# 392 products behind the last stage that read backwards, or hold columns with a step

## The chip, the cores and the metric

The kernel runs on one core of a Trainium2 chip. The time is that of the device for one execution, in microseconds (us). TensorE (PE in the profile) does the matrix products; each product is a load of a held 128x128 tile (PEld rows, LDWEIGHTS) and a stream of the other operand through it (PE rows, MATMUL) that adds into a bank of PSUM. VectorE (DVE), ScalarE (ACT), GpSimd (POOL) and the queue of SyncE (SP) do the rest.

## The reference

The reference is two stacks of four layers each over one sequence of 256 rows of 1024 numbers. The first stack has a gated feed-forward block, a mixer (spatial gating, dilated attention, forgetting attention, spatial gating) with an attention over 256 memory rows, and a second feed-forward block in each layer. The second stack has a mixer (compressed and windowed attention, stick-breaking attention, a convolution, block attention) and a squared-ReLU block in each layer. The last of all is the block

```
hm = _rms_norm(x, mlp_norm[i])
x = x + jnp.square(jax.nn.relu(hm @ mlp_w_up[i])) @ mlp_w_down[i]
```

with a width of 1024, a hidden width of 4096, and x as the result.

## The kernel before

One program runs the layers one after another as stages, and each engine has its own instruction list, written out by hand with semaphores between them. Weights come through a ring of eight slots, `ring`, of two rows of 512 columns each. ScalarE rounds each slot into `ring_hi` (the type float32r) and VectorE puts the remainder into `ring_lo`. The activations stand transposed as `act_hi` and `act_lo` (8 tiles of 256 columns), the hidden ones as `hid_hi` and `hid_lo` (32 tiles of 256). A float32 product is made of three float32r products: hi by hi, hi by lo and lo by hi.

There are two forms. In `hi_products` and `lo_product` (L797, L798, L801) an activation tile of 128 columns is held and 512 columns of the ring stream. In `turned_half` (L898 to L900) 128 columns of the ring are held and 256 columns of activations stream. Every operand of these is read forwards with neighbouring columns. Transposes (L776) go through the same engine as float32 tiles of 128 columns, into the two banks `T[0]` and `T[1]`. The convolution (L1308) is done in plain float32, with a window that moves by one column from tap to tap. The column sums of the convolution's norm (L1343) hold 128 columns for a stream of a single one.

`ring_hi` begins at a multiple of 1024 bytes within each partition. `act_hi` begins 64 bytes below one, and `hid_hi` follows it:

```
top[0] = -(-top[0] // 1024) * 1024 - 64
act_hi = sb("act_hi", [P, KT, SEQ], F32R)
```

The last stage is an `mlp` stage: `up_down` and in it `down`, whose last product is the last thing that PE does. VectorE then adds the result to `x` (L2163), half by half of the rows, and SP sends each half out and waits until it has landed.

Of the kernel before, what the change touches and what calls it, by code (L numbers as in the profile page):

```python
# [14 lines left out]
P = 128  # L15
SEQ = 256
# [4 lines left out]
HALF = 512  # L21
RING = 8
# [111 lines left out]
def build(nc, a, out, stages):  # L134
    with ExitStack() as ctx:
# [7 lines left out]
        def sb(name, shape, dt=F32, over=None, skip=0):  # L143

            size = int(np.prod(shape[1:])) * 4
            if over is None:
                at = top[0]
                top[0] += -(-size // 32) * 32
            else:
                at = where[over] + skip  # L150
            where[name] = at
            return nc.alloc_sbuf_tensor_at(name + "_sb", shape, dt, offset=at)
# [4 lines left out]
        ring_hi = sb("ring_hi", [P, RING, 2, HALF], F32R)  # L157
# [6 lines left out]
        act_hi = sb("act_hi", [P, KT, SEQ], F32R)  # L164
        act_lo = sb("act_lo", [P, KT, SEQ], F32R)
        hid_hi = sb("hid_hi", [P, 32, SEQ], F32R)
# [76 lines left out]
        def C(name):  # L243
            for t, w in ((con, WHERE), (con_1, WHERE_1), (con_2, WHERE_2)):
                if name in w:
                    at, n = w[name]
                    return t[:, at:at + n]

        ident = C("ident")
        upto, from_on, ones = C("upto"), C("from_on"), C("ones")  # L250
# [10 lines left out]
        T = [ctx.enter_context(nc.psum_tensor(f"T{b}", [P, HALF], F32)) for b in range(2)]  # L261
# [166 lines left out]
        def early_out(kind):  # L428
            return sum(what == "out" and TT - 1 in ts for what, _, ts, *_ in DEAL[kind])
# [28 lines left out]
        def widths_of(kind):  # L458
            if kind in FUSED_CHUNKS:
                return [sum(w for _, w in pieces) for pieces in FUSED_CHUNKS[kind]]  # L460
            return [w for _, w in chunks_of(2 * MEMW if kind == "mem_kv" else WIDTH[kind])]
# [300 lines left out]
        def _(pe):  # L762
            c = Counts()
            mm = nc.tensor.matmul
# [93 lines left out]
            def linear(lhs, width, start=2, after={}):  # L858

                n, g = c["unit"], c["g"]  # L860
                full = width // HALF
                widths = [w for _, w in chunks_of(width)]
                if start:
                    opening(n, g)
                pairs = (full - start) // 2
                if pairs > 1:
                    with pe.Fori(0, pairs) as i:
                        for d in (start, start + 1):
                            chunk(lhs, d % 2, HALF, n + d * CHUNK_UNITS, g + max(d - 1, 0) + 2 * i, RING, i)
                for d in range(start + (2 * pairs if pairs > 1 else 0), len(widths)):  # L870
                    chunk(lhs, d % 2, widths[d], n + d * CHUNK_UNITS, g + max(d - 1, 0))
                    if d in after:
                        after[d]()
                c["unit"] = n + len(widths) * CHUNK_UNITS
                c["g"] = g + len(widths)
# [522 lines left out]
            for kind, *arg in stages:  # L1398
                if kind == "mem_kv":
                    pe.wait_ge(memn_ready, c.up("memn"))  # L1400
                    linear(MEM_PAIR, 2 * MEMW, start=0)
                elif kind == "ffn":
                    up_down(FF1 // SEQ, True, FF1 // P)
                elif kind == "mlp":
                    up_down(FF2 // HALF, False, FF2 // P)
                elif kind in FUSED_CHUNKS:
                    fused(kind)
                elif kind == "conv":
                    conv()


        @block.scalar
# [1519 lines left out]
```

## Time and profile before

| | |
|---|---|
| median of the runs | 3305.53 us (two runs, 3302.63 and 3308.42) |
| the profiled execution, its own time | 3309.33 us |
| its span in the profile | 3307.6 us |
| PE busy with products | 3186.0 us, 96% of the span |
| granted TensorE clock, mean | 0.991 of full speed |

The span is what the profile covers, from the first to the last instruction; the execution's own time is 1.7 us more. In the rows, a product's duration reaches to its modelled end, which lies inside the next products: what a product costs in a dense stream is the distance from its start to the next one's start, called its spacing below.

### The profile page before, as it was taken

How to read it: one execution, taken by the hardware profiler on the slowest of the kernel's cores; microseconds unless marked ns; L12 is line 12 of the kernel's file. 1: busy time of each engine (PE TensorE's matmuls, PEld its weight loads, DVE VectorE, ACT ScalarE, POOL GpSimd, SP SyncE). 2: the span in 40 equal slices, each digit the busy share in tenths (PEclk: the TensorE clock that was granted, in tenths of full speed). 3: DMA queues.
4: the chain of work that ended last, by engine and by line, in shares of the span. 5: the costliest groups of instructions: out<-in, count | busy, mean ns of one | idle time of the engine just before them, and what ended most of it. 6: DMA issues, size and time to landing. Idle time of an engine off the chain costs nothing.

```text
span 3307.6 us, 52167 instructions
## 1 busy us (share of the span) xinstructions
PE 3186.0 (96%) x19661; PEld 2812.4 (85%) x19661; DVE 1952.7 (59%) x2911; ACT 1628.1 (49%) x2426; POOL 136.2 (4%) x230
## 2 busy tenths in 40 slices
PE   7999999999999999999999999999999999999999
PEld 6977989977898977897987897879788888987797
DVE  4656556565555554655556656566566558655663
ACT  5445545445444435544445444555354446545552
POOL 1000000000000000000000101000000000001000
PEclk9999999998999999999999999999999999999999
DMA  6654656552555543565654554425554550555364
GB/s 222 193 176 131 203 182 193 185 160 88 171 190 188 183 160 115 159 191 172 197 187 160 175 190 156 147 97 194 165 165 138 195 183 31 200 192 165 108 212 153
DMA packets 413280, 551.71 MB, mean 167 GB/s; under 512 B 33952, under 2 KB 263520, under 8 KB 413104
## 3 DMA queue, kind: packets, MB, share of 16 engines
q1 hardware_dynamic: 409248, 536.10, 50.3%
q0 software_dynamic: 2864, 10.38, 1.0%
q10 hardware_dynamic: 992, 2.84, 0.2%
q8 instruction: 115, 1.88, 0.2%
q14 instruction: 61, 0.50, 0.0%
HBM read 548.15 MB, written 1.05 MB: 166 GB/s over the span
## 4 chain that ended last, share of the span: by engine, by line
PE 86%; DVE 9%; ACT 3%; issue 1%; DMA 0%; POOL 0%; SPq 0%; DVEq 0%; ACTq 0%
PE G L797 15%; PE G L801 15%; PE G L798 15%; PE G L898 11%; PE G L899 11%; PE G L900 11%; DVE ring_lo_sb L1978 4%; PE T L776 2%; PE S L1001 1%; PE O L1029 1%; DVE act_hi_sb L1992 1%; ACT ring_hi_sb L1439 1%; DVE act_lo_sb L2002 1%; DVE work_sb L2182 0%; PE G L1308 0%
## 5 line engine op out<-in xcount | busy, mean ns | idle before, releaser
L1978 DVE TENSOR_TENSOR ring_lo_sb<-ring_sb,ring_hi_sb 128x1024 fp32r<-128x1024 f32 (+1 forms) x1028 | 1221.5, 1208 | 594.9 <-ACT ring_hi_sb L1439 576.2
L1439 ACT ACTIVATE ring_hi_sb<-ring_sb 128x1024 fp32r<-128x1024 f32 (+1 forms) x1028 | 1057.4, 1044 | 658.2 <-DMA ring_sb<-ffn_w_down 212.5
L898 PE MATMUL G<-act_hi_sb,ring_hi_sb 128*128 128x256 f32 x3136 | 876.5, 280 | 3.1 <-DVE ring_lo_sb L1978 3.1
L900 PE MATMUL G<-act_hi_sb,ring_lo_sb 128*128 128x256 f32 x3136 | 873.9, 279 | 0.0
L899 PE MATMUL G<-act_lo_sb,ring_hi_sb 128*128 128x256 f32 x3136 | 873.9, 279 | 0.0
L900 PEld LDWEIGHTS G<-act_hi_sb,ring_lo_sb 128*128 128x128 f32 x3136 | 593.7, 189 | 0.0
L898 PEld LDWEIGHTS G<-act_hi_sb,ring_hi_sb 128*128 128x128 f32 x3136 | 590.2, 188 | 3.4 <-issue 3.3
L899 PEld LDWEIGHTS G<-act_lo_sb,ring_hi_sb 128*128 128x128 f32 x3136 | 589.4, 188 | 0.0
L797 PE MATMUL G<-ring_hi_sb,hid_hi_sb 128*128 128x512 f32 x1456 | 575.6, 395 | 10.0 <-DVE hid_hi_sb L2011 6.6
L798 PE MATMUL G<-ring_lo_sb,hid_hi_sb 128*128 128x512 f32 x1456 | 574.9, 395 | 0.0
L801 PE MATMUL G<-ring_hi_sb,hid_lo_sb 128*128 128x512 f32 x1248 | 489.9, 393 | 0.0
L797 PE MATMUL G<-ring_hi_sb,act_hi_sb 128*128 128x512 f32 (+2 forms) x960 | 384.5, 401 | 35.8 <-DVE ring_lo_sb L1978 22.8
L798 PE MATMUL G<-ring_lo_sb,act_hi_sb 128*128 128x512 f32 (+2 forms) x960 | 369.3, 385 | 0.0
L797 PEld LDWEIGHTS G<-ring_hi_sb,hid_hi_sb 128*128 128x128 f32 x1456 | 275.3, 189 | 73.6 <-DVE hid_hi_sb L2011 8.3
L801 PE MATMUL G<-ring_hi_sb,act_lo_sb 128*128 128x512 f32 (+2 forms) x960 | 324.0, 381 | 7.7 <-DVE act_lo_sb L2002 7.7
L2051 DVE TENSOR_TENSOR work_sb<-G,work_sb 128x256 f32<-128x256 f32 (+1 forms) x240 | 117.0, 492 | 356.2 <-ACT work_sb L1490 356.2
L798 PEld LDWEIGHTS G<-ring_lo_sb,hid_hi_sb 128*128 128x128 f32 x1456 | 275.7, 189 | 59.6
L1490 ACT ACTIVATE work_sb<-G 128x256 f32<-128x256 f32 (+1 forms) x120 | 52.8, 440 | 499.7 <-PE G L900 404.1
L801 PEld LDWEIGHTS G<-ring_hi_sb,hid_lo_sb 128*128 128x128 f32 x1248 | 234.6, 188 | 48.8
L797 PEld LDWEIGHTS G<-ring_hi_sb,act_hi_sb 128*128 128x128 f32 x960 | 184.5, 192 | 95.9 <-DVE ring_lo_sb L1978 35.2
L801 PEld LDWEIGHTS G<-ring_hi_sb,act_lo_sb 128*128 128x128 f32 x960 | 180.2, 189 | 47.3 <-issue 12.7
L798 PEld LDWEIGHTS G<-ring_lo_sb,act_hi_sb 128*128 128x128 f32 x960 | 184.7, 192 | 31.9
(274 smaller groups left out, 2544.3 us busy)
## 6 DMA issues: line engine op xcount, KB each, us to landing
ring_sb<-ffn_w_gate_up SPq DMA_DIRECT2D x704, 256.0 KB, 3.9
ring_sb<-ffn_w_down SPq DMA_DIRECT2D x352, 256.0 KB, 3.8
ring_sb<-mlp_w_up SPq DMA_DIRECT2D x256, 256.0 KB, 3.8
ring_sb<-mlp_w_down SPq DMA_DIRECT2D x256, 256.0 KB, 3.7
ring_sb<-a_w_in SPq DMA_DIRECT2D x48, 256.0 KB, 4.2
ring_sb<-sb_w_in SPq DMA_DIRECT2D x48, 256.0 KB, 4.1
ring_sb<-moba_w_in SPq DMA_DIRECT2D x48, 256.0 KB, 4.0
ring_sb<-w_mem_kv SPq DMA_DIRECT2D x32, 256.0 KB, 4.0
```

Source lines behind the costliest of these rows:

```text
L776: last = nc.tensor.transpose(bank[0:m, at:at + P], src, ident)
L797: mm(dst, lhs[0][:, kt, ts], ring_hi[:, slot, k, 0:w], start=start, stop=False)
L798: mm(dst, lhs[0][:, kt, ts], ring_lo[:, slot, k, 0:w], start=False, stop=False)
L801: return mm(dst, lhs[1][:, kt, ts], ring_hi[:, slot, k, 0:w], start=False, stop=stop)
L898: mm(dst, hi, act_hi[:, kt, :], start=(kt == 0 and f == 0), stop=False, skip_group_check=True)
L899: mm(dst, hi, act_lo[:, kt, :], start=False, stop=False, skip_group_check=True)
L900: last = mm(dst, lo, act_hi[:, kt, :], start=False, stop=(kt == KT - 1), skip_group_check=True)
L1001: last = mm(S[:, t, 0:w], q, keys, start=(t == 0), stop=True, skip_group_check=True)
L1439: fn(ring_hi[:, s_, :, 0:w], ring[:, s_, :, 0:w], ACT.Copy).then_inc(hi_ready, 1)
L1490: fn(gated[:, par, 1, 0:w], G[:, 1, par, 0:w], f).then_inc(gated_ready, 1)
L1978: v.tensor_tensor(ring_lo[:, s_, :, 0:w], ring[:, s_, :, 0:w], ring_hi[:, s_, :, 0:w], ALU.subtract).then_inc(lo_ready, 1)
L2051: v.tensor_tensor(hid[:, par, t, 0:w], G[:, t, par, lo:lo + w], gated[:, par, t, 0:w], ALU.mult).then_inc(g_taken[t], 1)
```

## The change

Behind the last stage PE gets 28 blocks of products, with no semaphore before, among or behind them. Nothing reads what they write. Each block adds into `T[0]` and ends with one float32 transpose of a constant tile. A block is either 12 products that hold 128 columns of `act_hi` and stream 512 columns of a ring slot, or 16 products that hold 128 columns of a ring slot and stream 256 columns of `hid_hi`. The stream may begin 0, 16, 32 or 48 columns (0 to 192 bytes) later than a tile's start; where `back` is set, the stream is read from its last column to its first and is written so as well; a step of 2 or 4 takes the held columns from every second or fourth column.

| stream | step of the held columns | starts | products of 512 | products of 256 |
|---|---|---|---|---|
| backwards | 1 | 4 | 48 | 64 |
| backwards | 2 | 4 | 48 | 64 |
| forwards | 2 | 4 | 48 | 64 |
| backwards | 4 | 1 | 12 | 16 |
| forwards | 4 | 1 | 12 | 16 |

```diff
                 elif kind == "conv":
                     conv()
 
+            def read_orders():
+
+                def block_of(n_mm, lhs, rhs, back):
+                    for j in range(n_mm):
+                        m = rhs(j)
+                        dst = T[0][:, 0:m.shape[1]]
+                        if back:
+                            m, dst = m[:, ::-1], dst[:, ::-1]
+                        mm(dst, lhs(j), m, start=(j == 0), stop=True, skip_group_check=True)
+                    nc.tensor.transpose(T[0][:, 0:P], from_on, ident)
+
+                a_flat = act_hi[:, :, :].rearrange("p k n -> p (k n)")
+                h_flat = hid_hi[:, :, :].rearrange("p k n -> p (k n)")
+
+                def acts(step, off=0):
+                    return lambda j: a_flat[:, 2 * P * (j % 4) + off:2 * P * (j % 4) + off + step * P:step]
+
+                def weights(step):
+                    return lambda j: ring_hi[:, j % RING, 0, 0:step * P:step]
+
+                def units(off):
+                    return lambda j: ring_hi[:, j % RING, :, :].rearrange("p k n -> p (k n)")[:, off:off + HALF]
+
+                def rows(off):
+                    return lambda j: h_flat[:, SEQ * j + off:SEQ * j + off + SEQ]
+                for back, step in ((True, 1), (True, 2), (False, 2)):
+                    for off in (0, 16, 32, 48):
+                        block_of(12, acts(step), units(off), back)
+                        block_of(16, weights(step), rows(off), back)
+                for back in (True, False):
+                    block_of(12, acts(4), units(0), back)
+                    block_of(16, weights(4), rows(0), back)
+            read_orders()
+
 
```

On PE, at the end of its list, the new rows stand between the last product of the last stage and the branch that leaves the list (a product's names are the bank written, the streamed operand and the held one; `con_sb` holds the constants):

```order
 L798 MATMUL G<-ring_lo_sb,hid_hi_sb 128x512
 L801 MATMUL G<-ring_hi_sb,hid_lo_sb 128x512
+L1419 MATMUL T<-ring_hi_sb,act_hi_sb 128x512 x12
+L1420 MATMUL T<-con_sb 128x128
+L1419 MATMUL T<-hid_hi_sb,ring_hi_sb 128x256 x16
+L1420 MATMUL T<-con_sb 128x128
```

The four added rows stand there fourteen times; nothing was there before, and the lists of the other engines are the same but for their line numbers.

## Rows read from the trace of the kernel before

**Rows 1.** The page: its first line, busy time by engine, and the chain that ended last.

```profile
span 3307.6 us, 52167 instructions
...
PE 3186.0 (96%) x19661; PEld 2812.4 (85%) x19661; DVE 1952.7 (59%) x2911; ACT 1628.1 (49%) x2426; POOL 136.2 (4%) x230
...
PE 86%; DVE 9%; ACT 3%; issue 1%; DMA 0%; POOL 0%; SPq 0%; DVEq 0%; ACTq 0%
```

**Rows 2.** Timeline of the end: start, duration in us, engine, line, what.

```profile
3302.71 0.39 PE L798 MATMUL G<-ring_lo_sb,hid_hi_sb 128*128 128x512 f32 x1
...
3302.94 0.40 PE L801 MATMUL G<-ring_hi_sb,hid_lo_sb 128*128 128x512 f32 x1
3303.37 1.23 DVE L2163 TENSOR_TENSOR x_sb<-G,x_sb 128x1024 f32<-128x1024 f32 x1 [7.02 <-PE G L801]
3304.62 0.34 SPq L687 DMA_DIRECT2D out<-x_sb  x1
```

**Rows 3.** PE in four dense stretches: length, busy time (products), granted clock, DMA.

```profile
60.30:150.70 90.40, 90.40 (x769) 1.00 0.59 183
352.40:439.40 87.00, 87.00 (x770) 1.00 0.62 192
150.80:223.40 72.60, 72.60 (x314) 1.00 0.56 186
3215.30:3302.90 87.60, 87.60 (x385) 1.00 0.50 165
```

**Rows 4.** Timeline of PE around a group of four transposes.

```profile
3160.30 0.28 PE L900 MATMUL G<-act_hi_sb,ring_lo_sb 128*128 128x256 f32 x1
3160.42 0.60 PE L776 MATMUL T<-con_sb,work_sb 128*128 128x128 f32 x4
3160.78 0.37 PE L898 MATMUL G<-act_hi_sb,ring_hi_sb 128*128 128x256 f32 x1
3160.98 0.28 PE L899 MATMUL G<-act_lo_sb,ring_hi_sb 128*128 128x256 f32 x1
3161.10 0.28 PE L900 MATMUL G<-act_hi_sb,ring_lo_sb 128*128 128x256 f32 x1
```

**Rows 5.** Timeline of L1343: twelve loads for one-column streams, merged into one row.

```profile
2787.66 1.42 PEld L1343 LDWEIGHTS T<-con_sb,work_sb 128*128 128x128 f32 x12
```

**Rows 6.** Line 1308: count, duration in ns (least, median, most), first and last start.

```profile
L1308 PE MATMUL S<-conv_in_sb,diags_sb x42: 377/378/380, 2735.9 to 2744.8; 128*128 128x256 f32 x42
```

**Rows 7.** Line 1343: its loads, in the same columns.

```profile
L1343 PEld LDWEIGHTS T<-con_sb,work_sb x32: 187/192/192, 2787.7 to 2800.7; 128*128 128x128 f32 x32
```

## The prediction

> **What bounds the kernel now.** I read the page first, then the chain, then the end of the timeline, and last the spacing of products in dense stretches. The page shows PE busy for 3186.0 of 3307.6 us, and the chain runs through PE for 86% of the span [rows 1]: whatever is put on PE in order comes out as time, unless it lies where PE would have waited. So the question is what lies behind PE's last product. It starts at 3302.94; 0.23 us later, at 3303.17, PE could start another [rows 2]. VectorE adds the last half of the result from 3303.37 for 1.23 us, SP sends it at 3304.62, and the span ends at 3307.6, when it has landed and the program has closed [rows 1, 2]. From 3303.17 on PE has 4.4 us in which it is idle anyway. That is the whole cover of the change: added work of tens of microseconds sticks out of it by all but these 4.4 us.
>
> **What is added, and what is not.** The added products wait for nothing, and nobody waits for them: they write `T[0]`, which no engine reads any more, while VectorE's last addition reads another bank. No other engine's list changes, and no DMA is added to a queue. The output's landing goes on under the new products and is no longer last; what is last is PE's own end, and then the closing of the program. Of that closing the rows give only a bound: from the issue of the output, 3304.62 plus 0.34, to the end of the span are 2.6 us, which hold the landing too [rows 1, 2]. I take 0.5 us for PE's last drain and the closing, between 0.2 and 1. So the span grows by the added PE time less 3.9 us (3307.6 less 3303.17 less 0.5).
>
> **The plain price of the products.** The counts are 168 products of 512 columns, 224 of 256, and 28 transposes. Four stretches hold only such products. Their spacing is the length divided by the count less one, since the product before reaches into each window. L898 to L900 with 256 columns take 90.40/768 = 0.118 us in one stretch and 87.00/769 = 0.113 in another; the 512-column lines take 72.60/313 = 0.232 and 87.60/384 = 0.228, all at a granted clock of 1.00 [rows 3]. Two stretches of the same code thus differ by some 4%, so there are two paces. Around a group of transposes I see which one follows: after it the spacing of 256-column products is 0.12 [rows 4], the slower pace. Each added block begins behind a transpose and is only 12 or 16 products long, so I take the slower values: 168 x 0.232 = 39.0 us and 224 x 0.118 = 26.4 us. The faster ones would give 38.3 and 25.3. For the transposes: from the start of the L900 ahead of the group to the start of the L899 behind it are 0.68 us, of which two products take 0.24, so four transposes cost 0.44, or 0.11 each [rows 4]. A lone one might cost a little more, since its neighbours change on both sides; 28 x 0.11 = 3.1 us. The plain sum is 68.5 us (66.7 at the faster pace).
>
> **Held columns with a step.** No PE row of this kernel holds columns with a step, so I bound it. Where the stream is a single column, twelve loads of 128 neighbouring columns take 1.42 us, the last of them 0.19, so a load follows a load every (1.42 - 0.19)/11 = 0.112 us [rows 5, 7]. This says two things. A 256-column product at 0.113 to 0.118 is already as short as its load allows, so any lengthening of the load shows at once there. A 512-column product at 0.232 has 0.12 us of slack. The lower end is that the step is free. The upper end is that the load grows with the step, to 0.224 at two and 0.448 at four. Between them I go by the nearest row: the stream itself reads 512 columns, that is 2048 bytes of a partition, in 0.228 us [rows 3], so the memory passes 1024 bytes in 0.114. A step of two makes the load span 1024 bytes, for which 0.114 is enough, so I price it at nothing. A step of four spans 2048 bytes, so the load takes 0.228: for 32 products of 256 columns that is 32 x (0.228 - 0.118) = 3.5 us, and the 24 of 512 columns still hide it. Here the Trainium skill has a rule, in "SBUF — State Buffer", section "Door 1: The DMA port swizzle", the note on cachelines: the memory is read in lines of 16 bytes, full speed needs at least two hits in each line, and yet it calls a stride of four fp32 free. By its first half the sum is the one here (two columns of a line at a step of two, one at four); by its second the 3.5 us fall away. No row here can decide between them.
>
> **Streams that run backwards.** No row shows one either. The same columns are read and written, only in descending order. At the lower end that is free, or better: the load's 0.112 is a floor for 256 columns, and twice that for 512, which would put the plain sum at 168 x 0.224 + 224 x 0.112 + 3.1 = 65.8 us. At the upper end each column is a separate access at half the pace. The float32 windows of the convolution show such a half pace, 256 columns in (2744.8 - 2735.9)/41 = 0.217 us [rows 6]. That would add once more the time of all 252 backward products, 108 x 0.232 + 144 x 0.118 = 42.0 us. The convolution speaks for the lower end in one respect: its window starts one column later with each tap, and its shortest and longest duration are still 377 and 380 ns [rows 6], so an odd start costs nothing there. I take the lower end, at the plain price.
>
> **The starts.** In every float32r row the streamed and the held operand stand 64 bytes apart, or that and a multiple of 512; the new ones stand at -64, 0, 64, 128, 192 and 256. The two paces of rows 3 differ without any such change, and their 4% is the only measure that I have; a tenth, 6.5 us, is my bound for it, and I take none.
>
> **The sum.** 68.5 + 3.5 = 72.0 us of PE time, less 3.9, is 68.1 us. The profiled execution took 3309.33 us and would take 3377.4. It stands 3.8 us above the median of the runs, 3305.53, from which the forecast is 3373.6, rounded to 3374, or 2.1% more. About 2% (66.1 us) is what a measurement of this kernel can tell from no change. That line is crossed when PE's addition reaches 70.0 us.
>
> **Rivals.** First, the other side: order and step are both free, since a load of 2048 bytes is as quick as one of 512 and the bank takes columns in either order. Then PE's addition is 66.7 to 68.5 us and the time 3368.3 to 3370.1, at most 1.95% more. For it speaks that nothing in the trace is slowed by an odd start; against it, that loads have no slack at 256 columns. It decides up to 70.0 us, that is, up to 1.5 us of cost in all for step and order.
>
> Second, loads grow with the step: 128 products of 256 columns at a step of two go to 0.224 (13.6 us), 32 at four to 0.448 (10.6) and 24 of 512 at four to 0.448 (5.2). PE's addition is 97.9 us, the time 3399.5. For it: a load is already at half the stream's pace per column, so it may be bound by something else than the memory. Against it: bytes passed would then be a quarter of what the stream passes.
>
> Third, backward streams go at half pace: 42.0 us on top of 72.0, less the 1.7 us of step-four loads that they would hide, is 112.3, and the time 3413.9. For it speaks that a half pace exists [rows 6]; against it, that only the direction changes. The Trainium skill's "PSUM — Partial Sum Buffer", section "Specifications (TRN2)", says that PSUM has 8-byte lines and that a pattern which is not contiguous slows products a lot. Whether a descending one counts as contiguous it doesn't say, and no run here shows it.
>
> **How the numbers follow.** The forecast with costs of 1.5 to 15 us for step, order and starts (3371.6 to 3385) has 0.41; the first rival 0.28; the second 0.12; the third 0.17; something longer still 0.02. Slower by over 2% is then 0.72, of which I give 0.02 to the line next to it, so 0.70; within 2% has 0.29; faster would need the other stages to change, 0.01. The range runs from the first rival's lower end and the floor of 65.8 us, 3367, to the third rival, 3416. Backward streams that cost more than a half pace, or with growing loads on top, lie outside it.
>
> **What would show it.** In the profile after, the first stages are unchanged and the added rows begin near 3303.2, end near 3375, and nothing but the closing follows. Spacing tells each step: 0.118 and 0.232 in the blocks with a step of one or two in either direction, 0.228 for 256 columns at a step of four. Backward blocks near 0.24 and 0.46 show the third rival; 0.224 at a step of two shows the second; spacings that change with the start alone show what I priced at nothing. The prediction is wrong if blocks differ that I hold equal, or if PE waits for its instructions among them.

## The result, and the profile after

The changed kernel took 3374.95 us in the median of two runs (3364.45 and 3385.46), against 3305.53 before. The ratio is 1.0207, with a 95% interval from 1.0164 to 1.0251. Five more rounds in another set of runs (the experiment that repeats the change) gave 3375.66 against 3301.64, a ratio of 1.0215 from 1.0198 to 1.0232. So the change costs 69 to 74 us, some 2.1%; the forecast was 3374, that is 68.1 us more. The two runs of the changed kernel lie 21 us apart, so that the median meets the forecast to 1 us is luck; the rows below are the better check.

The profiled execution is the quicker of the two: 3364.45 us, with a span of 3362.7. These are the page's first line and the busy time by engine [rows 1]:

```profile
span 3362.7 us, 53007 instructions
...
PE 3245.0 (96%) x20081; PEld 2866.6 (85%) x20081; DVE 1952.7 (58%) x2911; ACT 1628.3 (48%) x2426; POOL 137.1 (4%) x230
```

PE has 420 records more, 392 products and 28 transposes, and the other engines have what they had. The end of the timeline answers to [rows 2] (start, duration, engine, line, what):

```profile
3289.02 0.39 PE L801 MATMUL G<-ring_hi_sb,hid_lo_sb 128*128 128x512 f32 x1
...
3289.45 1.23 DVE L2197 TENSOR_TENSOR x_sb<-G,x_sb 128x1024 f32<-128x1024 f32 x1 [7.02 <-PE G L801]
3290.71 0.34 SPq L687 DMA_DIRECT2D out<-x_sb  x1
```

The first added product starts at 3289.25, 0.23 us behind the last old one, with no wait. VectorE's addition and the output go on beneath the added products, and PE does not wait for them. Now the added rows themselves, as PE's timeline merges them; here are the first pair of blocks (backwards, step 1), a pair with backward streams and a step of 2, one forwards with a step of 2, and the last four blocks, which have a step of 4:

```profile
3289.25 2.96 PE L1419 MATMUL T<-ring_hi_sb,act_hi_sb 128*128 128x512 f32 x12
...
3292.08 2.13 PE L1419 MATMUL T<-hid_hi_sb,ring_hi_sb 128*128 128x256 f32 x16
...
3308.88 3.05 PE L1419 MATMUL T<-ring_hi_sb,act_hi_sb 128*128 128x512 f32 x12
...
3311.80 2.14 PE L1419 MATMUL T<-hid_hi_sb,ring_hi_sb 128*128 128x256 f32 x16
...
3328.61 3.05 PE L1419 MATMUL T<-ring_hi_sb,act_hi_sb 128*128 128x512 f32 x12
...
3331.52 2.17 PE L1419 MATMUL T<-hid_hi_sb,ring_hi_sb 128*128 128x256 f32 x16
...
3348.39 3.17 PE L1419 MATMUL T<-ring_hi_sb,act_hi_sb 128*128 128x512 f32 x12
...
3351.42 3.99 PE L1419 MATMUL T<-hid_hi_sb,ring_hi_sb 128*128 128x256 f32 x16
...
3355.27 3.21 PE L1419 MATMUL T<-ring_hi_sb,act_hi_sb 128*128 128x512 f32 x12
...
3358.35 4.02 PE L1419 MATMUL T<-hid_hi_sb,ring_hi_sb 128*128 128x256 f32 x16
3362.20 0.27 PE L1420 MATMUL T<-con_sb 128*128 128x128 f32 x1
```

A merged row runs from its first product's start to the modelled end of its last, so it is a little longer than the block costs; rows of equal count can be compared directly. Sixteen products of 256 columns take 2.13 to 2.20 us (the 2.20 is in a row not shown) whether the stream runs backwards or forwards and whether the step is one or two, and 3.99 and 4.02 at a step of four. Twelve of 512 columns go from 2.96 to 3.05 up to 3.17 and 3.21. The whole added part runs from 3289.25 to the last transpose at 3362.20, 72.95 us at a granted clock of 1.00, and 0.5 us later the span ends.

One thing is not as in the profile before: the old work ended 14 us earlier, since its first added product could start at 3289.25 and not at 3303.17. The windows of [rows 3] show where. In each of the eight feed-forward stages there is a loop stretch of 768 products L898 to L900. Here are two of these eight:

```profile
60.00:147.00 87.00, 87.00 (x771) 1.00 0.61 191
347.80:438.30 90.50, 90.50 (x771) 1.00 0.60 187
```

The first stretch took 90.4 us in the profile before and takes 87.0 here; the second took 87.0 and takes 90.5. It is the same code at the same granted clock of 1.00. Of the eight stretches five were slow before and two are slow after, which makes some 10 of the 14 us; the rest lies in the other stages. In the repeat below the old work ends at 3301.51, so the early end belongs to this execution and not to the change. It is why the span grew by 55.1 us only, while the medians differ by 69.

### The profile page after: what moved, and what is told of

Its sections match the earlier page's. It is cut to its first block, busy times and chain, and to the rows that moved or that the text cites. A ratio compares the mean times of both kernels' runs of the same rounds, so it can differ in the third digit from the quotient of the medians.

```text
span 3362.7 us, 53007 instructions
## 1 busy us (share of the span) xinstructions
PE 3245.0 (96%) x20081; PEld 2866.6 (85%) x20081; DVE 1952.7 (58%) x2911; ACT 1628.3 (48%) x2426; POOL 137.1 (4%) x230
## 4 chain that ended last, share of the span: by engine, by line
PE 87%; DVE 8%; ACT 3%; issue 1%; POOL 0%; DMA 0%; SPq 0%; DVEq 0%; ACTq 0%
PE G L797 15%; PE G L801 15%; PE G L798 15%; PE G L898 11%; PE G L900 11%; PE G L899 11%; DVE ring_lo_sb L2012 3%; PE T L776 2%; PE T L1419 2%; PE S L1001 1%; PE O L1029 1%; DVE act_hi_sb L2026 1%; ACT ring_hi_sb L1473 1%; DVE act_lo_sb L2036 1%; DVE work_sb L2216 0%
## 5 line engine op out<-in xcount | busy, mean ns | idle before, releaser
L898 PE MATMUL G<-act_hi_sb,ring_hi_sb 128*128 128x256 f32 x3136 | 872.6, 278 | 3.1 <-DVE ring_lo_sb L2012 3.1
L900 PE MATMUL G<-act_hi_sb,ring_lo_sb 128*128 128x256 f32 x3136 | 869.8, 277 | 0.0
L898 PEld LDWEIGHTS G<-act_hi_sb,ring_hi_sb 128*128 128x128 f32 x3136 | 588.9, 188 | 3.4 <-issue 3.3
L900 PEld LDWEIGHTS G<-act_hi_sb,ring_lo_sb 128*128 128x128 f32 x3136 | 591.6, 189 | 0.0
```

What stands on the lines that cost most here:

```text
L898: mm(dst, hi, act_hi[:, kt, :], start=(kt == 0 and f == 0), stop=False, skip_group_check=True)
L900: last = mm(dst, lo, act_hi[:, kt, :], start=False, stop=(kt == KT - 1), skip_group_check=True)
```

## The experiments

**All streams forwards, all steps one.** Everything else stays.

```diff
-for back, step in ((True, 1), (True, 2), (False, 2)):
+for back, step in ((False, 1), (False, 1), (False, 1)):
...
-for back in (True, False):
-    block_of(12, acts(4), units(0), back)
-    block_of(16, weights(4), rows(0), back)
+for back in (False, False):
+    block_of(12, acts(1), units(0), back)
+    block_of(16, weights(1), rows(0), back)
```

> All 28 blocks run forwards and hold neighbouring columns; counts, lengths and starts are those of the change. In the profile of the change the added rows run from 3289.25 to 3362.2 us, 73.0 us. Theory A (order and a step of two are free, only a step of four costs, about 3.8 us): the added part takes 69 us here, backward and forward blocks have the same spacings (0.233 and 0.119), and the four last blocks fall to those of the others. Rival B (the steps of two and the backward streams cost some per cent each, hidden in the spread): the added part takes 66 to 67 us, at the faster pace of 0.228 and 0.113.

Measured: 3364.72 us against 3297.69, a ratio of 1.0202 from 1.0184 to 1.022. That is 67 us; by the times alone this kernel cannot be told from the change. Three blocks of PE's timeline, all with a start of 0, and then PE in windows: three groups of eight blocks, and the last four:

```profile
3304.98 2.08 PE L1419 MATMUL T<-hid_hi_sb,ring_hi_sb 128*128 128x256 f32 x16
...
3363.68 2.13 PE L1419 MATMUL T<-hid_hi_sb,ring_hi_sb 128*128 128x256 f32 x16
...
3368.55 2.08 PE L1419 MATMUL T<-hid_hi_sb,ring_hi_sb 128*128 128x256 f32 x16
```

```profile
3302.21:3321.68 19.47, 19.47 (x121) 1.00 0.07 28
3321.68:3341.22 19.54, 19.54 (x124) 1.00 0.00 1
3341.22:3360.81 19.59, 19.59 (x123) 1.00 0.00 0
3360.81:3370.46 9.65, 9.65 (x62) 1.00 0.01 2
```

The added part is 3370.46 - 3302.21 = 68.25 us, 4.7 less than in the change. The last four blocks make 4.2 of it (9.65 us, in the change 13.81 from 3348.39 to 3362.20). The 24 blocks ahead of them differ by 0.5 us over 336 products, and no group hides a cost of another: the change's three groups (backwards; backwards with a step of two; forwards with a step of two) take 19.63, 19.73 and 19.78 us from start to start, each 0.2 us more than here. So order and a step of two cost next to nothing, and the step of four costs all but that. Rival B's 66 to 67 us did not come. Blocks that are alike in everything, as the three shown, still take 2.08 or 2.13 us.

**The set twice.** `read_orders()` is called two times.

> The whole set of blocks stands twice. Theory A (the added part is bound by PE alone and hides nothing but the 4 us at the end): PE's addition is 2 x 73 = 146 us and the time about 142 us over the kernel before, ratio 1.043. Rival B (part of the measured difference is not the added part but a different pace of the stages ahead of it, which differed by 14 us between the two profiles): the added part is still 146 us in the profile, but the start of the first added row moves by up to some 15 us between executions, and the runs of one kernel spread by as much.

Measured: 3442.71 us against 3297.69, ratio 1.0443 from 1.0426 to 1.046, that is 145 us more. In its timeline the added part goes from the first of these rows to the last:

```profile
3291.82 2.96 PE L1419 MATMUL T<-ring_hi_sb,act_hi_sb 128*128 128x512 f32 x12
...
3437.84 0.27 PE L1420 MATMUL T<-con_sb 128*128 128x128 f32 x1
```

These are 146.0 us, twice 73.0. The second set costs as much as the first; PE alone bounds both. Theory A's ratio of 1.043 lies inside the interval. Of rival B the fixed 146 us are borne out, and the moving start by the profiles (3291.82 here, 3289.25 and 3302.21 above); the four times of this run lie within 4 us of each other.

**Held columns with other steps.** Seven pairs of forward blocks.

```diff
+def wide(step):
+    return lambda j: ring_hi[:, j % RING, :, :].rearrange("p k n -> p (k n)")[:, 0:step * P:step]
+for step in (1, 2, 3, 4, 5, 6, 8):
+    block_of(12, acts(step), units(0), False)
+    block_of(16, wide(step), rows(0), False)
```

> Seven pairs of forward blocks with held columns at a step of 1, 2, 3, 4, 5, 6 and 8. Theory A (what counts is the bytes that a load spans, at the stream's pace of 1024 bytes in 0.114 us): spacing of 256-column products 0.118, 0.118, 0.171, 0.228, 0.285, 0.342, 0.456. Rival B (a fixed price per held column as soon as two neighbours no longer share a piece of memory): 0.118, 0.118, up to 0.233 at three, and 0.233 at four, five, six and eight alike. Rival C (the load grows with the step, 0.112 each): 0.118, 0.224 at two; the change's own profile already speaks against it with 0.119 at two.

The sixteen-product rows, by step from one to eight:

```profile
3296.35 2.08 PE L1419 MATMUL T<-hid_hi_sb,ring_hi_sb 128*128 128x256 f32 x16
...
3301.21 2.18 PE L1419 MATMUL T<-hid_hi_sb,ring_hi_sb 128*128 128x256 f32 x16
...
3306.26 3.04 PE L1419 MATMUL T<-hid_hi_sb,ring_hi_sb 128*128 128x256 f32 x16
...
3312.25 4.02 PE L1419 MATMUL T<-hid_hi_sb,ring_hi_sb 128*128 128x256 f32 x16
...
3319.22 3.92 PE L1419 MATMUL T<-hid_hi_sb,ring_hi_sb 128*128 128x256 f32 x16
...
3326.04 3.88 PE L1419 MATMUL T<-hid_hi_sb,ring_hi_sb 128*128 128x256 f32 x16
...
3332.95 4.14 PE L1419 MATMUL T<-hid_hi_sb,ring_hi_sb 128*128 128x256 f32 x16
```

Up to four, theory A and the rows agree (3.04 at three, 4.02 at four). Beyond four they part: by bytes spanned a step of eight would take 16 x 0.456 + 0.26, that is 7.6 us, and it takes 4.14; here 0.26 is what a row is longer than sixteen spacings (2.08 less 16 x 0.1135 at a step of one). The price stops growing where each held column lies four columns or more from the next. So it is not the span. Theory A falls; rival B gives the level of 0.23 from four on and left the value at three open. What fits all seven is a piece of four columns, 16 bytes: 128 columns at a step of three lie in 96 pieces, from four on in 128, and (3.04 - 0.26)/16 = 0.174 and (4.02 - 0.26)/16 = 0.235 us are 1.8 ns for each piece. The 64 pieces of a step of two would take 0.117 by that, hardly more than the load's own 0.112 us [rows 5].

That it is the load that grows can be read from the loads themselves, here at a step of one and of four (count, busy us, mean ns of one):

```profile
L1419 PEld LDWEIGHTS T<-hid_hi_sb,ring_hi_sb 128*128 128x128 f32 x16 | 1.9, 188 | 0.1
...
L1419 PEld LDWEIGHTS T<-hid_hi_sb,ring_hi_sb 128*128 128x128 f32 x16 | 3.8, 331 | 0.1
```

At two they take 195 ns, at three 261, at eight 339, all at a granted clock of 1.00.

The Trainium skill's "SBUF — State Buffer", section "Door 1: The DMA port swizzle", has such pieces: lines of 16 bytes, in which two hits are needed for full speed. For held columns this run agrees: a step of two takes two columns of each line and its row is 2.18, a step of four takes one and its row is 4.02. The other half of that note, which calls a step of four fp32 free, does not hold here.

**Streams and banks with gaps, and the two halves of running backwards.** Streams at steps one to four; a bank written in pairs with a gap of a pair; then blocks that only read backwards, and blocks that only write backwards.

```diff
+def far_units(step):
+    return lambda j: a_flat[:, 512 * (j % 2):512 * (j % 2) + step * SEQ:step]
+...
+for step in (1, 2, 3, 4):
+    block_of(16, weights(1), far_units(step), False)
+for j in range(16):
+    pairs(j)
+...
+for read, write in ((True, False), (False, True)):
+    turned(12, acts(1), units(0), read, write)
+    turned(16, weights(1), rows(0), read, write)
```

> Streams of 256 columns that are read with a step of 1, 2, 3 and 4, then 256 columns written as pairs with a gap of a pair between them, then blocks that only read backwards and only write backwards. Theory A (bytes spanned by the stream, at 1024 bytes in 0.114 us): 0.118, 0.228, 0.342, 0.456. Rival B (a fixed price per piece of memory, two columns of a piece still at full pace): 0.118 at two, and at four the double, 0.22 to 0.24, or more. Writing in pairs with gaps: 0.118 if a gap behind a pair is free, 0.22 or more if any gap slows the bank. Reading or writing backwards alone: 0.118 and 0.233 if neither costs; if one of them costs and the other hides it, one of the two blocks would show more than both together.

The rows in this order (L1419 the streams with a step, L1440 the pairs, L1447 the halves):

```profile
3293.81 2.00 PE L1419 MATMUL T<-act_hi_sb,ring_hi_sb 128*128 128x256 f32 x16
3295.68 3.92 PE L1419 MATMUL T<-act_hi_sb,ring_hi_sb 128*128 128x256 f32 x16
3299.47 3.87 PE L1419 MATMUL T<-act_hi_sb,ring_hi_sb 128*128 128x256 f32 x16
3303.20 3.98 PE L1419 MATMUL T<-act_hi_sb,ring_hi_sb 128*128 128x256 f32 x16
3307.05 2.08 PE L1440 MATMUL T<-hid_hi_sb,ring_hi_sb 128*128 128x256 f32 x16
3308.99 3.05 PE L1447 MATMUL T<-ring_hi_sb,act_hi_sb 128*128 128x512 f32 x12
3311.90 2.13 PE L1447 MATMUL T<-hid_hi_sb,ring_hi_sb 128*128 128x256 f32 x16
3313.90 3.00 PE L1447 MATMUL T<-ring_hi_sb,act_hi_sb 128*128 128x512 f32 x12
3316.77 2.08 PE L1447 MATMUL T<-hid_hi_sb,ring_hi_sb 128*128 128x256 f32 x16
```

A stream is dearer than a held tile: already a step of two halves its pace, and three and four cost no more than two. The loads of these blocks stay at 0.21 us or less, so it is the stream. Neither theory had all of that: A had the 0.228 at two but a growth up to 0.456, B full pace at two. Gaps behind each pair in the bank cost nothing. Reading backwards costs at most 0.05 us in a block, which is no more than blocks that are alike differ by, and writing backwards nothing: the change's backward blocks hide no cost under another.

**Where the streams start.** Forward blocks with starts from 0 to 256 columns.

```diff
+for off in (0, 1, 2, 3, 4, 8, 12, 16, 32, 64, 128, 256):
+    block_of(16, weights(1), rows(off), False)
+for off in (0, 1, 2, 4, 16, 64, 128, 256):
+    block_of(12, acts(1), units(off), False)
```

> Forward blocks with neighbouring held columns, whose streams start 0, 1, 2, 3, 4, 8, 12, 16, 32, 64, 128 and 256 columns behind a tile's start (256-column products), and 0, 1, 2, 4, 16, 64, 128 and 256 (512-column products). Theory A (the plain blocks showed 0.114 and 0.229 at a start of 0, and 0.118 to 0.120 and 0.231 to 0.235 at 16, 32 and 48, because the distance of the streamed to the held columns decides): starts of 64 and more columns, 256 bytes, repeat the value of 0, and those between have 0.117 to 0.120. Rival B (the pace is left over from what stood before the block, the start does nothing): the values vary without order, and 64, 128 and 256 differ from 0.

Some of the rows of 256 columns, for starts of 1, 64 and 128:

```profile
3291.91 2.21 PE L1419 MATMUL T<-hid_hi_sb,ring_hi_sb 128*128 128x256 f32 x16
...
3308.10 2.08 PE L1419 MATMUL T<-hid_hi_sb,ring_hi_sb 128*128 128x256 f32 x16
...
3310.05 2.13 PE L1419 MATMUL T<-hid_hi_sb,ring_hi_sb 128*128 128x256 f32 x16
```

The eleven rows that follow a transpose lie between 2.08 and 2.21; the start of 0 stands first here, behind a product, and takes 2.00. The blocks of 512 columns lie between 3.00 and 3.08. 64 columns give 2.08, but 128 and 256 give 2.13, so the distance alone doesn't set it and theory A falls in that part. An odd start of one column is the dearest. This run is not conclusive on more than the size of the effect: 0.13 us in a block of sixteen at most, of which the 0.05 between blocks of the plain set that are alike need not come from the start.

**What sets the two paces.** Runs of 48 products as in `turned_half`, each behind something else.

```diff
+for _ in range(2):
+    for n in (1, 2, 3, 4):
+        turns(n)
+        like_stage()
+    for n in (512, 384, 256):
+        wide_one(n)
+        like_stage()
+    for n in (384, 256):
+        turns(1)
+        wide_one(n)
+        like_stage()
```

> Runs of 48 products as the stages have them (128 columns of the ring held, 256 of the activations streamed), each behind something else: one, two, three and four transposes, a product of 512, 384 or 256 columns, and a transpose with a product of 384 or 256 behind it; the whole list twice. Theory A (the two paces of 0.1135 and 0.118 are set by what stands just ahead of a run and then stay): every run has one of the two paces from its second or third product to its end, and the second list repeats the first, run by run. Rival B (the pace is drawn anew each time): the second list differs from the first. Rival C (it is the operands): all runs have one pace.

Windows over the runs behind two and behind three transposes, in the first list and in the second (length, busy time, clock):

```profile
3310.11:3315.84 5.73, 5.73 (x51) 1.00 0.00 0
3316.09:3321.64 5.55, 5.55 (x51) 1.00 0.01 3
3361.80:3367.54 5.74, 5.74 (x51) 1.00 0.00 0
3367.79:3373.33 5.54, 5.54 (x52) 1.00 0.00 0
```

Behind two transposes the 48 products take 5.73 and 5.74 us, behind three 5.55 and 5.54. Behind a lone product of 256 columns the pace was the slow one too (5.66 us, not shown), behind all else, a transpose followed by that same product included, the fast one (5.45 to 5.55), and the second list repeated the first. So in code without waits, at the same clock, what stands ahead sets the pace, and the operands are the same throughout: rivals B and C fall here. Whether it is the kind of instruction ahead or the moment at which the run begins, this list does not tell apart.

**The change once more.** No edit; five rounds.

> The changed kernel once more, in five rounds. Theory A: PE's addition is 73.0 us again, to 0.2 us, whatever the start of it, and the difference of the medians is 73 less 4, 69 us, ratio 1.021, since the pace of the eight loop stretches varies alike in both kernels. Rival B (the longer program puts the loop stretches into another pace): the mean number of slow stretches differs between the kernels and the ratio lies outside 1.0195 to 1.0225.

Measured: the ratio of 1.0215 given above. The first and the last added row of the profile:

```profile
3301.51 2.96 PE L1419 MATMUL T<-ring_hi_sb,act_hi_sb 128*128 128x512 f32 x12
...
3374.47 0.27 PE L1420 MATMUL T<-con_sb 128*128 128x128 f32 x1
```

These are 72.96 us, in a span of 3375.0; three of the eight loop stretches were slow. Theory A holds for the addition, which is the same to 0.01 us at a start that lay 12 us later. The ratio lies inside rival B's bounds; the medians differ by 74 us, more than theory A's 69, but the interval goes from 65 to 77.

**A product ahead of each loop.** Since a product of 512 columns was followed by the fast pace both times, the kernel before got one, into the bank `S`, ahead of the eight loops; a second variant got one of 384 columns.

```diff
                 pairs = (n_chunks - 3) // 2
+                if paired:
+                    mm(S[:, :, :].rearrange("p t n -> p (t n)")[:, 0:512], act_hi[:, 0, 0:P],
+                       act_hi[:, 0:2, :].rearrange("p k n -> p (k n)")[:, 0:512], start=True, stop=True, skip_group_check=True)
                 with pe.Fori(0, pairs) as i:
```

> The kernel before, with one product of 512 columns into the bank S ahead of the loop of each of the eight feed-forward stages, which nobody reads. Theory A (what stands just ahead of a run sets its pace, and a product of 512 columns sets the fast one, as it did in both lists of the run on paces): all eight loop stretches of 768 products run at 0.1135 us, where before about three of eight ran at 0.118; a slow one costs 3.4 us more, the added products cost 8 x 0.24 = 1.9 us, so the time falls by some 8 us, ratio 0.9975, and the spread between executions shrinks. Rival B (the pace is drawn by the moment at which the loop begins, whatever stands ahead): two to four stretches are slow again and the ratio is 1.000 to 1.001.

> The same with a product of 384 columns, which also set the fast pace both times but ran for 0.18 us. Theory A: all eight stretches fast, ratio 0.997. Rival B: as without it, ratio 1.000 to 1.001.

Measured: with 512 columns 3299.43 us against 3297.68, ratio 1.0004 from 0.9994 to 1.0013; with 384 columns 3305.04, ratio 1.0019 from 1.0007 to 1.003. The profiled execution of the first, its quickest at 3291.28 us, did have all eight stretches at 87.0 us; that of the second had four slow ones, here one of them:

```profile
1059.30:1149.60 90.30, 90.30 (x768) 1.00 0.60 187
```

Theory A falls for 384 columns by these rows. For 512 one profile agrees and the times don't: no gain came out. What draws the pace inside the stages stays open, and so does what the other eleven executions looked like. Neither variant beats the kernel before; the second is 0.2% slower.

**Streams in pieces.** Pairs and fours of neighbouring columns with gaps.

```diff
+def streamed(every, first, n):
+    return lambda j: h_flat[:, 1024 * (j % 4):1024 * (j % 4) + 1024] \
+        .rearrange("p (x e) -> p x e", e=every)[:, 0:SEQ // n, first:first + n]
...
+for every, first, n in ((4, 0, 2), (8, 0, 2), (8, 3, 2), (8, 0, 4), (8, 2, 4), (8, 1, 2)):
+    flat(16, weights(1), streamed(every, first, n))
```

> Streams of 256 columns that are read in pieces of neighbours with gaps: pairs of each four columns, pairs of each eight that begin at column 0, at column 3, fours of each eight that begin at column 0 and at column 2, pairs of each eight that begin at column 1. Streams with a step of two, three and four all took 0.23 us. Theory A (memory is read in lines of four columns and each line costs 0.9 us per 512): pairs touch as many lines as a step of two does, so 0.23; fours on a line 0.114, fours that straddle two lines 0.23. Rival B (two neighbouring columns are read at once and a lone one costs as much as two): all pairs run at 0.114 to 0.12, perhaps but for those that begin at an odd column (3 and 1), and fours too.

```profile
3291.75 3.84 PE L1446 MATMUL T<-hid_hi_sb,ring_hi_sb 128*128 128x256 f32 x16
...
3295.45 3.98 PE L1446 MATMUL T<-hid_hi_sb,ring_hi_sb 128*128 128x256 f32 x16
...
3299.30 3.97 PE L1446 MATMUL T<-hid_hi_sb,ring_hi_sb 128*128 128x256 f32 x16
...
3303.14 2.13 PE L1446 MATMUL T<-hid_hi_sb,ring_hi_sb 128*128 128x256 f32 x16
...
3305.14 3.92 PE L1446 MATMUL T<-hid_hi_sb,ring_hi_sb 128*128 128x256 f32 x16
```

Fours that begin at column 0 run at the full pace with gaps as long as themselves between them; the same fours two columns later take 3.92, and all pairs take 3.84 to 3.98, wherever they begin (the sixth block, pairs from column 1, is not shown and takes 3.97). `hid_hi` begins at a multiple of 64 bytes, so a four at column 0 is 16 aligned bytes. Rival B falls; the piece of four columns is what a stream needs whole. Two columns of a piece, enough for a held tile, are not enough for a stream. Theory A's values hold here, but its count of lines doesn't carry the streams with a step of three or four, which touch 192 and 256 lines and take no more than a step of two: a stream that doesn't use whole lines costs some 0.9 ns for each column, whatever the gaps.

## Why the prediction was right

**The end of PE's list.** That all but some 4 us would stick out, with 0.5 us of closing behind, is what the timeline shows: 0.5 us from the last transpose to the end of the span, no wait ahead of the added part. The second set's 73 us in the experiment that doubled it show that nothing in it was hidden. The start, 3303.17, was wrong for this execution, 3289.25. That is no property of the change: the old work ends up to 14 us apart, in part with the paces of the loop stretches. The times cannot confirm the 3.9 us that were taken off: in the plain set, the doubled one and the repeat the medians grew by 3 to 5 us more than the added part less 3.9, each time inside the interval. The profiles do, by the idle PE behind 3303.17 before and the 0.5 us after.

**The plain price.** 68.5 us were forecast and 68.25 measured with forward streams and a step of one. The choice of the slower pace for short blocks behind transposes was right for most of them: rows of sixteen show 2.13 to 2.20 us in the change and 2.08 only in a few blocks of the plain set. Taken at its word, the prediction's last sign of being wrong is met in a small way, since blocks that it held equal differ by up to 0.07 us; PE did not wait among them.

**Backward streams and the step of two.** Both were priced at nothing, and 336 products cost 0.5 us more than forwards. The third rival (half pace, 42 us) and the second (loads growing with the step, 29 us) are refuted by the rows of the change itself. The half pace that the third rival had named does exist, but for streams that leave columns out.

**The step of four.** 3.5 us were forecast, 4.2 measured: a block of 256-column products grew by 1.86 and 1.94 us (3.99 and 4.02 against 2.13 and 2.08 in the same places of the plain set) and not by 16 x 0.11 = 1.76, and those of 512 columns, which I had hide it, by 0.17 and 0.21 (3.17 and 3.21 against 3.00). Most of that lies behind the transpose ahead of each block, where the second product starts 0.44 us after the first and not 0.32. The size was near, for a reason that fell: I priced bytes spanned, and a step of eight costs hardly more than four. That the two prices meet at a step of four is luck.

**The starts.** Priced at nothing. They move a block of sixteen by 0.13 us at most, and the plain sum held without them. An odd start, which I read from the convolution as free, is the dearest of those run (2.21).

**The sum.** 72.0 us of PE time forecast, 72.95 measured, 72.96 in the repeat. The terms missed by 0.25 us too much (plain price), 0.5 too little (order and step of two) and 0.7 too little (step of four). The first rival, order and step all free, missed by the 0.5 and the 4.2 us: its 68.5 us are what the plain blocks took. Its time would have been 3370; runs that lie 21 us apart can't decide between that and 3374, the rows can. The 2% that I took for the least that can be told from no change is not the noise of this kernel: the intervals of the longer runs are 0.2 to 0.4% wide.

## What to carry to other kernels

Behind the last stage there is no cover but the output's own landing, so products added there are priced by count and spacing alone, and the spacing is best read from a dense stretch of the same shape at the same clock. A 256-column float32r product is as short as its load of 128 columns allows, so look at the held operand's layout before the streamed one's: a step of two is all but free there, a step of four doubles the product; a stream must use its 16-byte pieces (four float32r columns) whole, and may do so in either direction. One profile's span is a poor measure of such a change: compare the rows of the part that was changed.

## What the runs showed that was not expected

The same loop of 768 products takes 87.0 or 90.4 us at the same granted clock, drawn anew in each execution, which accounts for some 10 of the 14 us between the ends of the old work in two profiles. It is not all: with three slow stretches each, the old work ended at 3293.81 in one profile (the streams with a step) and at 3301.51 in another (the repeat). In straight code the pace followed what stood just ahead: 5.74 us for 48 products behind two transposes, 5.55 behind three, repeatable to 0.01 us; a product put ahead of the loops did not make the kernel faster.

A bank written in pairs with gaps cost nothing (2.08 us for sixteen products). The Trainium skill's "PSUM — Partial Sum Buffer", section "Specifications (TRN2)", says that any pattern which isn't contiguous slows products significantly; pairs of 8 bytes with gaps, and a descending order, did not in these runs. Single columns with gaps in a bank were not run.
